# Layer 1 attention: query norm moved into the exponential's scale, a ones column in the values, row-wise value products, and an output projection by head groups in native fp32

## The chip, the cores and the metric

The kernel runs on all 8 NeuronCores of one Trainium2 chip. Each core works on its own 128 rows of the output, with the same program and the same weights, and no core sends anything to another. The metric is the device time in microseconds of the slowest core. TensorE (PE) multiplies matrices, VectorE (DVE), ScalarE (ACT) and GpSimd (POOL) work on elements, and SyncE (SP) issues the DMA transfers of the weights.

## The reference, cut to what matters

Two decoder layers on `x` (1, 1024, 1024) float32. Layer 0 is a retention and dilated attention mixer and a squared-ReLU MLP; the change leaves its arithmetic alone. Layer 1, where the change is, starts with sliding-window attention (window 128, 16 query heads, 4 key and value heads, head size 64, a learned sink for each query head):

```python
def swa_mixer(h, positions, w_qkv, b_qkv, w_out, q_gain, k_gain, sinks):
    proj = h @ w_qkv + b_qkv
    q, k, v = jnp.split(proj, cuts, axis=-1)
    q = rope(rmsnorm(to_heads(q, 16), q_gain), positions, 16, 500000.0)
    k = rope(rmsnorm(to_heads(k, 4), k_gain), positions, 16, 500000.0)
    o, _ = banded_attn(q, k, to_heads(v, 4), 127, sinks)   # softmax, sink added to the denominator
    return from_heads(o) @ w_out
...
x = x + swa_mixer(rmsnorm(x, norm_mix[1]), ...)
h = rmsnorm(x, norm_mlp[1])
x = x + jnp.square(jax.nn.relu(h @ mlp_w_up[1])) @ mlp_w_down[1]
```

## The kernel before

**Tiles and loops.** Layer 0 is computed for two tiles of 128 tokens, the core's own (tile 7) and the one ahead of it (tile 6), because layer 1 attends over both. Layer 1's queries, output projection and MLP are computed for tile 7 alone. The MLP of layer 0 is a loop over 16 pieces `j` (`up0`, `down0`), the MLP of layer 1 a loop over 8 pieces (`up1`, `down1`).

**Weights.** All weights come as chunks of 128x2048 floats (1 MB). SP issues them in the order of the list `STREAM` into six raw buffers (line 403); the transfer into a raw buffer waits until the chunk six places earlier has been split, and SP waits in order, so one late buffer holds up all later chunks. A split makes two fp32r parts of a chunk: ACT copies it rounded into `W_hi` (line 953), DVE subtracts (line 1318), and for some chunks POOL takes the last 768 columns of the subtraction (line 1830). `W_hi` and `W_lo` have four slots, given out in the order of `W_NAMES`; `after(name)` is the chunk that takes over the slot of `name`. A product is made of three fp32r matmuls (`three`, lines 418 to 420): hi by hi, hi by lo, lo by hi.

**Order.** Every engine has its own hand-written list of work, and semaphores tie the lists together. An engine that waits holds up everything behind it on its list. At the seam between the layers:

- PE: `finished` for the last pieces of layer 0, `project1` for keys and values of tile 7 (KV, 7), queries of heads 0 to 7 (Q, 0), (KV, 6), queries of heads 8 to 15 (Q, 1), with transposes of normed keys and queries (`turn_keys1` line 826, `turn_queries1` line 819) between them. Then, for each group `g` of four heads, `scores1` (line 842), `turn_probs1` (line 854, eight transposes), `values1` (line 864). When all four groups are done, the output projection: `added` for chunks OB0 and OB1, `finished` for OB2 and OB3. Then `up1`.
- DVE: bias, then for queries and keys alike `head_norm1`: sum of squares (line 1696), request to POOL for the power -1/2 (line 1837), gain, product with the inverse root (line 1706), rope (lines 1395 to 1399). `maxima1` adds the mask and takes row maxima (line 1729), `normalise1` divides the 128x1024 probabilities of a group by their sums (line 1746), `out1_lo` makes the low part of the output. Between these stand the splits of Q0 to Q3 and OB0 to OB3.
- ACT: squares, copies out of PSUM, `probs1` (line 1249: exponentials with the sum of each row as accumulated output), `probs_T1` (line 1256), `out1` (line 1260), and its halves of the same splits.

In `values1` the values are the stationary operand and the turned probabilities (128x256) the moving one, so that the output comes out already turned for the projection.

Of the kernel before, what the change touches and what calls it, by code (L numbers as in the profile page):

```python
# [7 lines left out]
class Steps:  # L8
# [9 lines left out]
    def wait(self):  # L18
# [3 lines left out]
P = 128  # L22
# [3 lines left out]
OWN = 2  # L26
# [13 lines left out]
N0, N1 = 16, 8  # L40

# [4 lines left out]
           + [n for j in range(N0 + 1) for n in (["UA%d" % j] if j < N0 else []) + (["DA%d" % (j - 1)] if j else [])]  # L46
           + ["KV0", "KV1", "Q0", "Q1", "Q2", "Q3"]
# [6 lines left out]
W_AT = [(w - 2 * (w >= WI["EV0"]) - 2 * (w >= WI["Q2"])) % W_SLOTS for w in range(len(W_NAMES))]  # L54
# [19 lines left out]
         + [("KV", 7), ("Q", 0), ("KV", 6), ("Q", 1)])  # L74
# [17 lines left out]
ALONE = ["EV0", "EV1", "OA0", "OA1", "OA2", "OA3", "UA0", "UA1", "DA0", "UA2"] + W_NAMES[WI["Q0"]:]  # L92
# [16 lines left out]
def build_program(nc):  # L109
# [22 lines left out]
    with ctx:  # L132
# [52 lines left out]

        raw23 = place("raw23", v_at, [P, 2, CHUNK])
# [24 lines left out]
        ss1, rh1 = bst_cols[:, 0:QH + 8], bst_cols[:, QH + 8:2 * QH + 16]  # L211

# [42 lines left out]
        Gkv = place("Gkv", lo_at + 6144, [P, OWN, 512])  # L255
        Gq = place("Gq", lo_at + 10240, [P, D])
        k1n = place("k1n", lo_at + 14336, [P, OWN, KVH, 2, HD])
        q1n = place("q1n", lo_at + 18432, [P, QH, HD])
# [3 lines left out]
        m1_hi = place("m1_hi", hi_at + 20480, [P, KD, P], f32r)  # L262
        m1_lo = place("m1_lo", hi_at + 4096, [P, KD, P], f32r)
# [27 lines left out]
        def gemm_bank(n):  # L291
            return ps[:, 6 + n % 2 if beside_scores(n) else n % GB, :]

# [22 lines left out]
        b_added, l1_sq, k1_ready, q1_ready, t1_done, t1_copied = [  # L316
            sem(n) for n in ("b_added", "l1_sq", "k1_ready", "q1_ready", "t1_done", "t1_copied")]
        z_done, z_max, z_exp, z_ready, zT_done, zT_copied, zv_done, m1_hi_done, m1_ready = [
            sem(n) for n in ("z_done", "z_max", "z_exp", "z_ready", "zT_done", "zT_copied", "zv_done", "m1_hi_done", "m1_ready")]
# [19 lines left out]
        ADDED = ["OA0", "OA1"] + ["DA%d" % j for j in range(N0 - 2)] + ["OB0", "OB1"] + \  # L339
# [4 lines left out]
        for names, banks_done in ((("OA2", "OA3"), ACC_OA), (("DA%d" % (N0 - 2), "DA%d" % (N0 - 1)), ACC_DA), (("OB2", "OB3"), ACC_OB)):  # L344
            for n in names:
                CHUNK_USED[n] = (acc_done, banks_done)
# [6 lines left out]
        def bank_read(n):  # L353
            name, k = GEMMS[n]
            if name == "Y":
                return y_lo, k + 1
            if name in ("KV", "Q"):
                return b_added, n - GI[("KV", 7)] + 1
            return g_act, sum(g[0] != "Y" for g in GEMMS[:n + 1])
# [9 lines left out]
        def after(name):  # L369

            w = WI[name] + W_SLOTS
            return W_NAMES[w] if w < len(W_NAMES) else None
# [4 lines left out]
        def _(sp):  # L377
            sp.dma_start(param[:, :], param_in).then_inc(param_full, 16)
            for r, name in enumerate(STREAM):
                q = RAW_BEFORE[r]  # L380
                if q is not None:

                    before = STREAM[q]
                    if before[:2] == "XT":
                        sp.wait_ge(xt_lo, KD * (int(before[2]) + 1))
                    elif before[:2] == "XS":
                        sp.wait_ge(xs_sq, int(before[2]) + 1)
                    else:
                        sp.wait_ge(w_lo_dve, WI[before] + 1)
                        sp.wait_ge(w_lo_pool, POOL_TURN[WI[before]])  # L390
# [22 lines left out]
        def _(pe):  # L413
# [8 lines left out]
            def chunk(name):  # L422

                pe.wait_ge(w_lo_dve, WI[name] + 1)
                pe.wait_ge(w_lo_pool, POOL_TURN[WI[name]])

            def pair(name, a, b):
                s = at_chunk(name)
                return W_hi[:, s, a:b], W_lo[:, s, a:b]
# [381 lines left out]
            project1(("KV", 7), ("KV0", "KV1"), 1, True, after_half)  # L811
            project1(("Q", 0), ("Q0", "Q1"), 1, True)
            pe.wait_ge(nT_lo, 8)
            project1(("KV", 6), ("KV0", "KV1"), 0, False)

            def turn_queries1(i):
                pe.wait_ge(q1_ready, i + 1)
                for c in range(4):
                    last = nc.tensor.transpose(ps[:, 6 + i, P * c:P * (c + 1)],
                                               q1n[:, 8 * i + 2 * c:8 * i + 2 * c + 2, :].rearrange("p a d -> p (a d)"), ident)  # L820
# [9 lines left out]
            turn_keys1(1, 1)  # L830
            project1(("Q", 1), ("Q2", "Q3"), 1, True, lambda d: d == KD - 2 and turn_queries1(0))
            turn_keys1(0, 2)

            def scores1(g):
                b = 2 * (g % 2)
# [10 lines left out]
            def turn_probs1(g):  # L846

                pe.wait_ge(z_ready, g + 1)
# [9 lines left out]
            def values1(g):  # L858
# [7 lines left out]
                last.then_inc(zv_done, 1)  # L866


            pe.wait_ge(t1_copied, 3)
            pe.wait_ge(b_added, 4)  # L870
            scores1(0)
            scores1(1)
            turn_queries1(1)

# [4 lines left out]
            for g in range(1, KVH):  # L879
                turn_probs1(g)  # L880
                values1(g - 1)
            values1(KVH - 1)
            pe.wait_ge(z_max, KVH)
            def mixed1(k, i):
                return m1_hi[:, k, :], m1_lo[:, k, :]

            for c in range(2):
                pe.wait_ge(m1_ready, c + 1)
                added("OB%d" % c, lambda k, i: mixed1(2 * c + k, i), 1, 0, c == 0)
            pe.wait_ge(m1_ready, 3)  # L890
            finished(("OB2", "OB3"), lambda k, i: mixed1(4 + k, i), (0,), 0, lambda: pe.wait_ge(m1_ready, 4),
                     lambda n, k: norm_turn(4, 1, 4, 0) if (n, k) == (1, 3) else None)

# [47 lines left out]
        def _(act):  # L941
# [3 lines left out]
            def split(name):  # L945
# [7 lines left out]
                A(W_hi[:, W_AT[w], :], src, ACT.Copy).then_inc(w_hi, 1)  # L953
# [221 lines left out]
            def mean_square_x(n, i):  # L1175
                act.wait_ge(x_added, 2 * n + 2)
                A(junk[:, i, :], X[:, i, :], ACT.Square, scale=1.0 / 32, accum_out=mn[:, n:n + 1]).then_inc(n_sq, 1)
# [18 lines left out]
            for j in range(N0):  # L1196
# [11 lines left out]
                if 1 <= j < N0 - 1:  # L1208
                    split(after("DA%d" % (j - 1)))
            norm_hi(2, 4, H_hi[:, :, P:2 * P])  # L1210
            split("Q0")
            norm_hi(3, 6, H_hi[:, :, 0:P])
            act.dma_start(gB[:, :], gains_in[2]).then_inc(g_full, 16)
            split("Q1")
            mean_square_x(2, 1)
            mean_square_x(3, 0)


            def squares1(n, dst, src):
                act.wait_ge(b_added, n)  # L1220
                A(dst, src, ACT.Square, scale=1.0 / 8).then_inc(l1_sq, 1)

            def copy_queries1(i):
                act.wait_ge(t1_done, 2 * i + 2)
# [6 lines left out]
            squares1(1, junk[:, 0, 256:512], Gkv[:, 1, 0:256])  # L1231
            split("Q2")
            squares1(2, junk[:, 1, 0:512], Gq[:, 0:512])
            split("Q3")
            copy_keys1(1, 1)
            squares1(3, junk[:, 0, 0:256], Gkv[:, 0, 0:256])
            copy_queries1(0)
            copy_keys1(0, 3)
            squares1(4, junk[:, 1, 512:1024], Gq[:, 512:1024])
# [18 lines left out]
            def out1(g):  # L1258
                act.wait_ge(zv_done, g + 1)
                A(m1_hi[:, 2 * g:2 * g + 2, :], ps[:, 6 + g % 2, 0:256].rearrange("p (j n) -> p j n", j=2), ACT.Copy).then_inc(m1_hi_done, 1)  # L1260

            probs1(0)
            copy_queries1(1)
# [4 lines left out]
            for g in range(KVH):  # L1268
                probs_T1(g)
# [732 lines left out]
```

## Time and profile before

| | us |
|---|---|
| median of 3 runs (615.07, 616.73, 678.76) | 616.73 |
| the profiled execution's own time | 615.13 |
| its span, slowest of 8 cores (core 7) | 612.2 |
| spans of the 8 cores | 609.2 to 612.2 |

Some 3 us lie around the span. The page's busy shares are PE 93%, DVE 63%, ACT 52%, POOL 30%. All times below are from the start of the span of core 7. A row of a timeline gives start, duration, engine, line, operation, output and inputs, a count, and in brackets how long the engine had been idle before it and what it had waited for.

### The profile page before, as it was taken

To read this page: it belongs to the slowest core of one execution; us is meant where nothing else is said; L and a number is where in the kernel's file an instruction comes from. 1 tells how busy PE (TensorE), PEld (TensorE's weight loads), DVE (VectorE), ACT (ScalarE), POOL (GpSimd) and SP (SyncE) were. 2 spreads that over 40 slices of the span, in tenths; PEclk is the share of its full clock that TensorE was granted. 3 is DMA by queue.
4 is the path that set the end of the run, shared out by engine and by line. 5 is a ranking of instruction groups with operands and counts; after the bars stand their busy time and mean duration, and the time that the engine had idled before them with its cause. 6 is when DMAs were issued, how large, how long until landed. Compare 5 with 4: busy or idle time off the path is not lost.

```text
span 612.1 us, 8882 instructions; the slowest of 8 cores (609.2 to 612.2 us)
## 1 busy us (share of the span) xinstructions
PE 571.1 (93%) x3608; PEld 483.2 (79%) x3608; DVE 383.4 (63%) x576; ACT 317.9 (52%) x394; POOL 181.3 (30%) x95
## 2 busy tenths in 40 slices
PE   1999999999998999899999999999996698999996
PEld 1889899888875788799999899899774466787875
DVE  6577637468838545577343333443678967979884
ACT  5684655403544664365443443443354575777662
POOL 2403993314321000026556466465213000000000
PEclk9999999999998999999999999999999699999999
DMA  8877434330413207499845635635354436999980
GB/s 267 302 243 258 146 139 149 126 138 2 137 70 136 72 29 218 152 305 346 276 181 196 210 146 206 207 140 209 133 172 137 138 127 177 306 337 344 343 290 34
DMA packets 17031, 115.43 MB, mean 189 GB/s; under 512 B 2016, under 2 KB 2272, under 8 KB 3552
## 3 DMA queue, kind: packets, MB, share of 16 engines
q1 hardware_dynamic: 15552, 108.98, 52.4%
q10 hardware_dynamic: 1440, 5.90, 3.0%
q8 instruction: 28, 0.46, 0.3%
q14 instruction: 11, 0.09, 0.0%
HBM read 114.35 MB, written 0.52 MB: 188 GB/s over the span
## 4 chain that ended last, share of the span: by engine, by line
PE 65%; DVE 15%; POOL 6%; ACT 5%; DMA 5%; issue 4%; SPq 0%; ACTq 0%; DVEq 0%
PE ps L418 19%; PE ps L420 19%; PE ps L419 19%; DVE W_lo L1318 7%; DMA raw<-w_in 4%; ACT W_hi L953 3%; POOL W_lo L1830 2%; PE ps L670 2%; PE ps L655 1%; PE ps L643 1%; POOL st L1837 1%; DMA raw<-xs_in 1%; PE ps L730 1%; PE ps L477 1%; DVE Z L1729 1%
## 5 line engine op out<-in xcount | busy, mean ns | idle before, releaser
L1318 DVE TENSOR_TENSOR W_lo<-raw,W_hi 128x2048 fp32r<-128x2048 f32 (+1 forms) x95 | 185.3, 1971 | 88.2 <-ACT W_hi L953 88.0
L953 ACT ACTIVATE W_hi<-raw 128x2048 fp32r<-128x2048 f32 x95 | 179.4, 1910 | 67.8 <-PE ps L420 33.2
L1830 POOL TENSOR_TENSOR W_lo<-raw,W_hi 128x768 fp32r<-128x768 f32 x45 | 132.4, 2948 | 188.9 <-ACT W_hi L953 188.9
L418 PE MATMUL ps<-W_hi,hT_hi 128*128 128x512 f32 (+1 forms) x256 | 95.3, 372 | 14.0 <-DVE hT_lo L1326 13.4
L420 PE MATMUL ps<-W_hi,hT_lo 128*128 128x512 f32 (+1 forms) x256 | 92.3, 361 | 0.0
L419 PE MATMUL ps<-W_lo,hT_hi 128*128 128x512 f32 (+1 forms) x256 | 92.3, 361 | 0.0
L418 PE MATMUL ps<-W_hi,a_hi 128*128 128x512 f32 x192 | 76.1, 396 | 3.6 <-DVE a_lo L1797 3.5
L419 PE MATMUL ps<-W_lo,a_hi 128*128 128x512 f32 x192 | 74.9, 390 | 0.0
L420 PE MATMUL ps<-W_hi,a_lo 128*128 128x512 f32 x192 | 74.8, 390 | 0.0
L418 PE MATMUL ps<-H_hi,W_hi 128*128 128x256 f32 x256 | 72.4, 283 | 0.0
L420 PE MATMUL ps<-H_hi,W_lo 128*128 128x256 f32 x256 | 72.4, 283 | 0.0
L419 PE MATMUL ps<-H_lo,W_hi 128*128 128x256 f32 x256 | 72.4, 283 | 0.0
L418 PEld LDWEIGHTS ps<-W_hi,hT_hi 128*128 128x128 f32 x256 | 49.4, 193 | 25.6 <-issue 19.6
L1837 POOL TENSOR_TENSOR st<-st 128x8 f32<-128x8 f32 (+3 forms) x21 | 31.1, 1483 | 98.2 <-DVE st L1333 98.1
L420 PEld LDWEIGHTS ps<-W_hi,hT_lo 128*128 128x128 f32 x256 | 49.3, 193 | 7.2
L419 PEld LDWEIGHTS ps<-W_lo,hT_hi 128*128 128x128 f32 x256 | 49.5, 193 | 5.8
L418 PEld LDWEIGHTS ps<-H_hi,W_hi 128*128 128x128 f32 x256 | 49.1, 192 | 0.8 <-issue 0.2
L419 PEld LDWEIGHTS ps<-H_lo,W_hi 128*128 128x128 f32 x256 | 49.1, 192 | 0.6
L420 PEld LDWEIGHTS ps<-H_hi,W_lo 128*128 128x128 f32 x256 | 49.1, 192 | 0.0
L418 PEld LDWEIGHTS ps<-W_hi,a_hi 128*128 128x128 f32 x192 | 36.1, 188 | 13.0 <-DVE a_lo L1797 5.5
L420 PEld LDWEIGHTS ps<-W_hi,a_lo 128*128 128x128 f32 x192 | 36.1, 188 | 7.7
L418 PE MATMUL ps<-W_hi,H_hi 128*128 128x512 f32 x96 | 39.0, 406 | 2.6 <-DVE W_lo L1318 0.9
(203 smaller groups left out, 860.7 us busy)
## 6 DMA issues: line engine op xcount, KB each, us to landing
raw<-w_in SPq DMA_DIRECT2D x92, 1024.0 KB, 6.4
raw<-xs_in SPq DMA_DIRECT2D x7, 1024.0 KB, 7.0
raw<-xt_in SPq DMA_DIRECT2D x3, 1024.0 KB, 8.0
nlm<-nlm_in ACTq DMA_DIRECT2D x2, 1024.0 KB, 6.3
gB<-gains_in ACTq DMA_DIRECT2D x3, 512.0 KB, 3.2
raw<-xt_in SPq DMA_DIRECT2D x2, 512.0 KB, 8.5
X<-xs_in ACTq DMA_DIRECT2D x1, 1024.0 KB, 8.5
bias<-bias_in ACTq DMA_DIRECT2D x1, 768.0 KB, 6.3
```

The lines of the kernel that those rows point to most:

```text
L418: mm(o, a[0], b[0], start=first, stop=False)
L419: mm(o, a[0], b[1], start=False, stop=False)
L420: return mm(o, a[1], b[0], start=False, stop=last)
L477: last = nc.tensor.transpose(ps[:, 4 + j % 2, P * m:P * (m + 1)], kn[:, j % 2, P * m:P * (m + 1)], ident)
L643: last = mm(ps[CQ * j:CQ * (j + 1), 2 * ((w + 1) % 2) + e, P * at:P * (at + m)], qT0[r, j, i, c, :], kT0[r, tiles[at]:tiles[at] + m, j, :] ...
L655: last = nc.tensor.transpose(ps[:, 4 + u % 2, P * k:P * (k + 1)], Pm[u % P_BUFS][:, P * k:P * (k + 1)], ident)
L670: last = mm(o[HD * e:HD * (e + 1), CQ * c0:CQ * c1], V[:, tile, HD * (2 * p + e):HD * (2 * p + e + 1)], PT0[i][:, c0:c1, e, k, CQ * p:CQ * ...
L730: last = nc.tensor.transpose(banks(bank, 2)[:, P * d:P * (d + 1)], xn[:, i, P * d:P * (d + 1)], ident)
L953: A(W_hi[:, W_AT[w], :], src, ACT.Copy).then_inc(w_hi, 1)
L1318: E.tensor_tensor(W_lo[:, s, c], raws[RAW_AT[RI[name]]][:, c], W_hi[:, s, c].bitcast(f32), ALU.subtract).then_inc(w_lo_dve, 1)
L1830: E.tensor_tensor(W_lo[:, s, c], raws[RAW_AT[RI[name]]][:, c], W_hi[:, s, c].bitcast(f32), ALU.subtract).then_inc(w_lo_pool, 1)
L1837: E.tensor_tensor(dst, dst, neghalf[:, 0:dst.shape[-1]], ALU.pow).then_inc(pow_done, 1)
```

## The change

- **Queries.** The inverse root of the query norm is no longer multiplied into the queries. Gain and rope factors are put together into a table `qtab` once, early in layer 0; queries are roped unnormed in place. The inverse root goes into the row maxima (one 128x4 product for each group) and, negated (`nrh1`), into the exponential as its scale for each row. The gain of the unrotated dimensions goes into the key gain.
- **Values.** The values of each head get a 65th column of ones, so that a value product gives the sum of the probabilities too; the exponentials no longer accumulate. In `values1` the turned probabilities (128x128 for a head) are now stationary and the values (65 columns) moving; `normalise1` divides the 128x256 output of a group, read from PSUM, in place of the 128x1024 probabilities. The divided output is turned by two transposes (`turn_out1`) and copied (`out1`).
- **Output projection.** OB0 to OB3 are not split any more: `project_out1(g)` multiplies the plain fp32 output of group `g` by the raw chunk OB`g`, four 512-column fp32 matmuls for each group, between the attention work of the groups. Their raw buffers are let go by those matmuls.
- **Order and places.** Q0 and Q1 are streamed and split during pieces 9 and 10 of layer 0's MLP (POOL taking its part) into two extra slots; (Q, 0) is projected ahead of the keys. UB0a and UB0b, the first chunks of layer 1's MLP, are split during the attention, UB1a and UB1b at its end. Keys and values get their biases in separate instructions.

```diff
-           + ["KV0", "KV1", "Q0", "Q1", "Q2", "Q3"]
+              + (["Q0"] if j == EARLY + 2 else ["Q1"] if j == EARLY + 3 else [])]
+           + ["KV0", "KV1", "Q2", "Q3"]
...
-         + [("KV", 7), ("Q", 0), ("KV", 6), ("Q", 1)])
+         + [("Q", 0), ("KV", 7), ("KV", 6), ("Q", 1)])
...
 (SP, before a transfer into a raw buffer)
+                    elif before[:2] == "OB":
+                        sp.wait_ge(*CHUNK_USED[before])
...
 (PE)
+            project1(("Q", 0), ("Q0", "Q1"), 1, True, after_half)
+            project1(("KV", 7), ("KV0", "KV1"), 1, True)
+            pe.wait_ge(nT_lo, 8)
+            project1(("KV", 6), ("KV0", "KV1"), 0, False, lambda d: d == 4 and turn_queries1(0))
+            project1(("Q", 1), ("Q2", "Q3"), 1, True, lambda d: d == 2 and turn_keys1(1, 1))
             turn_keys1(0, 2)
...
             def values1(g):
-                for e in range(2):
+                for n in range(4):
                     for k in range(2):
-                        last = mm(ps[HD * e:HD * (e + 1), 6 + g % 2, 0:256], Gkv[:, k, 256 + HD * g:256 + HD * (g + 1)],
-                                  PT_1[:, g % 2, 512 * k + 256 * e:512 * k + 256 * (e + 1)], start=k == 0, stop=k == 1)
+                        at = 512 * k + 256 * (n % 2) + P * (n // 2)
+                        last = mm(ps[:, 6 + g % 2, (HD + 1) * n:(HD + 1) * (n + 1)], PT_1[:, g % 2, at:at + P], V1[:, k, g, :],
+                                  start=k == 0, stop=k == 1)
+            def turn_out1(g):
+                pe.wait_ge(o_normed, g + 1)
+                for c in range(2):
+                    last = nc.tensor.transpose(ps[:, 6 + g % 2, P * c:P * (c + 1)], o1n[:, g % 2, P * c:P * (c + 1)], ident)
+            def project_out1(g):
+                pe.wait_ge(m1_ready, g + 1)
+                raw_wait(pe, "OB%d" % g)
+                for c in range(2):
+                    for k in (2 * g, 2 * g + 1):
+                        if (g, c, k) == (KVH - 1, 1, KD - 1):
+                            norm_turn(4, 1, 4, 0)
+                        w = 1024 * (k % 2) + 512 * c
+                        last = mm(ps[:, 2 + c, :], m1[:, k, :], raws[RAW_AT[RI["OB%d" % g]]][:, w:w + 512],
+                                  start=k == 0, stop=k == KD - 1)
...
+            scores1(0)
             pe.wait_ge(b_added, 4)
-            scores1(0)
             scores1(1)
             turn_queries1(1)
-
             pe.wait_ge(t1_copied, 4)
             scores1(2)
             turn_probs1(0)
             scores1(3)
+            values1(0)
+            turn_probs1(1)
+            turn_out1(0)
+            values1(1)
+            pe.wait_ge(z_max, 3)
+            project_out1(0)
+            for g in range(2, KVH):
                 turn_probs1(g)
+                turn_out1(g - 1)
+                values1(g)
+                project_out1(g - 1)
+            turn_out1(KVH - 1)
+            project_out1(KVH - 1)
...
 (ACT)
+            squares1(b_added, 1, sqq[0][:, :], Gq[:, 0:512])
             copy_queries1(0)
+            squares1(kb_added, 1, sqk[:, 1, :], Gk[:, 1, :])
+            copy_keys1(1, 2)
+            squares1(kb_added, 2, sqk[:, 0, :], Gk[:, 0, :])
+            split("UB0a")
+            split("UB0b")
             copy_keys1(0, 3)
+            squares1(b_added, 4, sqq[1][:, :], Gq[:, 512:1024])
+            copy_queries1(1)
...
-                    last = A(Z[g % 3][:, c], Z[g % 3][:, c], ACT.Exp, scale=-1.0, bias=negm[:, h:h + 1], accum_out=den[:, h:h + 1])
+                    last = A(Z[g % 3][:, c], Z[g % 3][:, c], ACT.Exp, scale=nrh1[:, h:h + 1], bias=negm[:, h:h + 1])
...
             probs1(0)
             probs1(1)
+            probs_T1(0)
+            probs1(2)
+            out1(0)
+            probs_T1(1)
+            probs1(3)
+            out1(1)
+            probs_T1(2)
+            out1(2)
+            probs_T1(3)
+            split("UB1a")
+            out1(3)
+            split("UB1b")
...
 (DVE)
             add_bias(GI[("Q", 1)], Gq[:, 512:1024], 2)
-            queries1(1, lambda: maxima1(0))
+            queries1(1)
+            maxima1(0)
+            scale1 = query_squares(1)
             maxima1(1)
+            query_scale(1, scale1)
+            split("UB0a")
+            maxima1(2)
             normalise1(0)
-            split("OB0")
-            split("OB1")
-            maxima1(2)
+            maxima1(3)
             normalise1(1)
-            maxima1(3)
+            split("UB0b")
             normalise1(2)
             normalise1(3)
+            split("UB1a")
```

## Rows read from the trace of the kernel before

**Rows 1.** The page, part 2: granted TensorE clock in 40 equal slices, tenths.

```profile
PEclk9999999999998999999999999999999699999999
```

**Rows 2.** Windows: stretch and length, busy PE, PEld, DVE, ACT, POOL, clock, DMA share, GB/s.

```profile
441.00:470.00 29.00, 25.16 (x116) 19.46 (x116) 22.07 (x42) 14.15 (x17) 5.35 (x5) 1.00 0.49 163
470.00:498.00 28.00, 19.27 (x102) 12.77 (x101) 23.34 (x66) 20.89 (x49) 2.01 (x1) 0.76 0.22 75
498.00:511.00 13.00, 11.35 (x52) 8.79 (x50) 9.33 (x9) 5.22 (x5) 0.00 (x0) 1.00 0.80 258
511.00:522.00 11.00, 10.44 (x46) 7.80 (x47) 8.33 (x10) 7.77 (x8) 0.00 (x0) 1.00 0.40 153
522.00:594.00 72.00, 69.94 (x317) 56.84 (x316) 63.68 (x38) 53.12 (x38) 0.00 (x0) 1.00 1.00 336
```

**Rows 3.** Chain of waits, 440 to 512: start, duration on the chain, what.

```profile
462.88 0.74 DVE Gkv L1691
...
470.33 0.70 DVE st L1696
...
477.22 1.23 DVE Z L1746
478.44 4.40 DVE W_lo L1318 x2
...
493.61 1.90 ACT W_hi L953
```

**Rows 4.** Timeline of PE, 446 to 512.

```profile
448.10 0.47 PE L418 MATMUL ps<-W_hi,H_hi 128*128 128x512 f32 x1 [0.91 <-issue]
...
468.43 0.65 PE L826 MATMUL ps<-const,k1n 128*128 128x128 f32 x4 [1.18 <-DVE k1n L1719]
469.77 2.10 PE L842 MATMUL ps<-kT,qT 64*128 64x256 f32 x16 [0.69 <-ACT kT L1229]
...
493.62 1.09 PE L854 MATMUL ps<-const,Z 128*128 128x128 f32 x8 [0.35 <-DVE Z L1746]
494.65 1.09 PE L864 MATMUL ps<-PT,Gkv 128*64 128x256 f32 x8
...
497.50 0.50 PE L418 MATMUL ps<-W_hi,m_hi 128*128 128x512 f32 x1
...
509.92 0.40 PE L420 MATMUL ps<-W_hi,m_lo 128*128 128x512 f32 x1
```

**Rows 5.** Windows: one piece of layer 0's MLP, columns as in rows 2.

```profile
415.90:427.10 11.20, 11.20 (x74) 10.24 (x74) 4.37 (x4) 4.95 (x4) 6.32 (x2) 1.00 0.56 196
```

**Rows 6.** Timeline of DVE, 471 to 485.

```profile
471.74 0.42 DVE L1729 CUSTOM_DVE_ANT_0 Z<-ps,swm 128x256 f32<-128x256 f32 x1
...
473.43 0.17 DVE L1736 TENSOR_TENSOR st<-st,param 128x4 f32<-128x4 f32 x1
...
484.46 0.16 DVE L1736 TENSOR_TENSOR st<-st,param 128x4 f32<-128x4 f32 x1
```

**Rows 7.** Timeline of ACT, 473 to 492.

```profile
473.73 0.19 ACT L1245 ACTIVATE st<-st 128x4 f32<-128x4 f32 x1
...
475.70 0.19 ACT L1249 ACTIVATION_READ_ACCUMULATOR Z<-Z,st 128x1 f32 x1
...
480.90 1.02 ACT L1256 ACTIVATE PT<-ps 128x1024 f32<-128x1024 f32 x1 [1.80 <-PE ps L854]
...
491.21 0.36 ACT L1260 ACTIVATE m_hi<-ps 128x256 fp32r<-128x256 f32 x1
```

**Rows 8.** Timeline of POOL: the power request for the second half of the queries.

```profile
471.31 2.01 POOL L1837 TENSOR_TENSOR st<-st 128x8 f32<-128x8 f32 x1 [4.44 <-DVE st L1333]
```

**Rows 9.** Chain of waits, 120 to 132 (layer 0's retention): start, duration, what.

```profile
120.11 0.23 PE ps L420
...
121.69 1.34 PE ps L498 x12
```

**Rows 10.** Timeline of ACT, layer 1's MLP: the last of its waits for a chunk.

```profile
590.62 1.92 ACT L953 ACTIVATE W_hi<-raw 128x2048 fp32r<-128x2048 f32 x1 [0.51 <-DMA raw<-w_in]
```

More of the change, by code:

```diff
@@ L51, with slot_of @@
 WI = {n: i for i, n in enumerate(W_NAMES)}
-W_AT = [(w - 2 * (w >= WI["EV0"]) - 2 * (w >= WI["Q2"])) % W_SLOTS for w in range(len(W_NAMES))]
+def slot_of(w):
+    n = W_NAMES[w]
+    if n[:2] == "OB":
+        return None
+    if n in ("Q0", "Q1"):
+        return W_SLOTS + int(n[1])
+    return (w - 2 * (w >= WI["EV0"]) - (w > WI["Q0"]) - (w > WI["Q1"])) % W_SLOTS
+W_AT = [slot_of(w) for w in range(len(W_NAMES))]
+SPLITS = [sum(at is not None for at in W_AT[:w + 1]) for w in range(len(W_NAMES))]
 W_BEFORE = [max([q for q in range(w) if W_AT[q] == W_AT[w]], default=None) for w in range(len(W_NAMES))]
@@ L337, in build_program @@
         CHUNK_USED["RG0"], CHUNK_USED["XF0"] = (rg0_used, 1), (xf0_used, 1)
-        ADDED = ["OA0", "OA1"] + ["DA%d" % j for j in range(N0 - 2)] + ["OB0", "OB1"] + \
+        ADDED = ["OA0", "OA1"] + ["DA%d" % j for j in range(N0 - 2)] + ["OB0", "OB1", "OB2"] + \
                 ["DB%d%s" % (j, h) for j in range(N1 - 1) for h in "ab"]
@@ L369, in after @@
         def after(name):
[L371 to L372 removed]
+            return next((n for w, n in enumerate(W_NAMES) if w > WI[name] and W_AT[w] == W_AT[WI[name]]), None)
         block = ctx.enter_context(nc.Block())
@@ new lines, in query_squares, with query_scale @@
+            def query_squares(i):
+                c = slice(8 + 8 * i, 16 + 8 * i)
+                step.did(E.tensor_reduce(ss1[:, c], sqq[i][:, :].rearrange("p (h d) -> p h d", h=8), AX.X, ALU.add))
+                step.wait()
+                ask(rh1[:, c], ss1[:, c])
+                return asked[0]
+            def query_scale(i, turn):
+                dve.wait_ge(pow_done, turn)
+                step.did(E.tensor_scalar(nrh1[:, 8 * i:8 * i + 8], rh1[:, 8 + 8 * i:16 + 8 * i], -1.0, None, ALU.mult))
@@ L1717, in keys1 @@
+                step.did(rope_first(k1n[:, i, :, 0, :], FAR + i, KVH))
                 step.wait()
@@ L1732, in maxima1 @@
                 c = slice(4 * g, 4 * g + 4)
+                step.wait()
+                step.did(E.tensor_tensor(negr[:, c], negr[:, c], rh1[:, 8 + 4 * g:12 + 4 * g], ALU.mult))
                 step.wait()
@@ L1779, in _ @@
             normalise1(3)
-            for g in (1, 2):
-                out1_lo(g)
-                split("OB%d" % (g + 1))
-            out1_lo(KVH - 1)
-            for c in range(2):
-                split(after("OB%d" % c))
-            add_sums(4, 1, 0, ACC_OB - 1, norm=2, between=lambda c: c == 1 and norm_lo(4, 4, H1_hi[:, :, :], H1_lo[:, :, :], 0))
+            split("UB1a")
+            add_sums(4, 1, 2, ACC_OB - 1, norm=2, between=lambda c: c == 1 and norm_lo(4, 4, H1_hi[:, :, :], H1_lo[:, :, :], 0))
@@ L1788, in _ @@
             norm_lo(4, 4, H1_hi[:, :, :], H1_lo[:, :, :], 1)
-            split(after("OB2"))
-            split(after("OB3"))
+            split("UB1b")
             inverse_square(4)
@@ L1884, in _ @@
                     split(after("DA%d" % (j - 1)))
-            for n in (2, 3):
-                power(rn[:, n:n + 1])
+                if j in (EARLY, EARLY + 1):
+                    split("Q%d" % (j - EARLY))
+            power(rn[:, 2:3])
+            power(rh1[:, 8:16])
+            power(rn[:, 3:4])
             power(rh1[:, 4:4 + KVH])
-            power(rh1[:, 8:16])
             power(rh1[:, 0:KVH])
```

239 lines of the change are left out of this document (122 added, 117 removed).

## The prediction

> **What bounds the kernel now.** The page comes first: in 40 slices of 15.3 us the granted clock falls below 0.9 twice, to 0.8 in the 13th and to 0.6 in the 32nd, which is 474 to 490 [rows 1]; the larger fall lies at the seam between the layers, so I look there. The windows by stretch show it in numbers [rows 2]. From 441 to 470 (projections of layer 1) PE is busy 25.2 of 29 us, from 470 to 498 (attention) 19.3 of 28 at a mean clock of 0.76, from 498 to 511 (output projection) 11.4 of 13. Elsewhere PE is the bound: a piece of layer 0's MLP keeps it busy 11.2 of 11.2 us, with ACT at 5.0, DVE at 4.4 and POOL at 6.3 [rows 5]. In layer 1's MLP there is a second bound beside it: from 522 to 594 the DMA engines are busy all the time at 336 GB/s [rows 2], and ACT begins to wait for chunks, 0.51 us before the last of these waits ends [rows 10].
>
> The chain of waits through the seam [rows 3] shows what the attention waits for: the keys' chain on DVE, then dividing the probabilities (1.23), then two splits of OB0 and OB1 in a row (4.40) that stand on DVE's list ahead of the third maxima, then a split on ACT (1.90) ahead of the last copy of turned probabilities. These are what the change takes out.
>
> **The change part by part.** I walk the seam from 441, where (PE) the first projection of layer 1 starts in both kernels, to T, the end of the output projection: before, 509.92 + 0.40 = 510.3 [rows 4].
>
> *Early Q0 and Q1.* In each of pieces 9 and 10 ACT gets 1.9, DVE 1.5 and POOL about 3.2 us more (a split as in the same piece, halves of its ACT and POOL sums). In an 11.2 us piece that leaves ACT at 6.9, DVE at 5.9, POOL at 9.5 [rows 5]: PE covers it, I cost it at nothing. Were POOL 1.8 us slower yet, up to 2 us a piece would show. The eight small operations for `qtab`, some 0.2 each [rows 6], stand ahead of DA0's split, whose product comes a whole 11.2 us piece later: nothing. The DMA of the two chunks falls into a stretch with a share of 0.56 [rows 5].
>
> *Projections to first scores.* (Q, 0) no longer waits 0.91 for its split [rows 4]. The four projections of 24 matmuls at 0.23 [rows 9] end near 464.8. The keys of tile 6 decide when the scores start. Before, their bias ended at 462.88 + 0.74 = 463.6 [rows 3] and their transposes started at 468.43 [rows 4], 4.8 later, with query work in between. Now the bias (keys alone) comes after the first keys' chain at about 460.6, their square waits on ACT's list behind the copy of the first keys (461.8), and reduce, power, gain, product, rope and copy take 3.4: ready at 465.2, transposes and copy 1.3, first scores at 466.5 against 469.77 [rows 4]. 3.3 us earlier.
>
> *To the third maxima.* Scores 1.05 (eight matmuls took 2.10) [rows 4]; maxima of a group 1.9 (471.74 to 473.43 + 0.17) [rows 6], 2.1 with the new 128x4 product; then the squares' sum 0.7 [rows 3] and the request 0.15, maxima again 2.1, the negated scale 0.2 (POOL's power of 2.0 [rows 8] is hidden behind those maxima; without that cover it would cost up to 2), one split UB0a 2.2 (half of 4.40) [rows 3], maxima 2.1. From 466.5 that is 10.6: third maxima end at 477.1, against 484.46 + 0.16 = 484.6 [rows 6]. 7.5 us earlier: one split less there, and the division of 1.23 gone.
>
> *To the first piece of the projection.* ACT's list sets it: exponentials of the third group 1.8 (four took 473.73 to 475.89 with the reads of accumulated sums; without them some 0.1 each less), output copy 0.4, copy of turned probabilities 1.0 [rows 7], then the second group's values. These are 8 products, now with 65 columns and 128-column weights, in place of 4 with 256. Nearest rows: eight records of 128x256 took 1.09 [rows 4], twelve records of 128 columns with a full 128x128 weight 1.34, 0.112 each, two records to a product [rows 9]. Sixteen records are at most 16 x 0.112 = 1.8 and, at 65 of 128 columns, at least 0.9; I take 1.1, columns being fewer than in any of these. Ends: 481.3.
>
> *The projection.* Split: 48 matmuls x 0.23 = 11.0 [rows 9]. Native: 16 products of 512 columns, no row of before has that form. From the twelve records: 2 x 0.112 for 128 columns, four times that for 512, 0.9 each, 14.3 in all. From the half-wide ones: four products of 256 columns in 1.09 [rows 4], 0.55 for 512, 8.7 in all; but their operations stand in pairs of half the array. I take 14.3, 3.6 a group, from the row with the full array. The Trainium skill, page "FP8 and Floating Point Precision", section "TensorE Precision Notes", says that true fp32 takes four passes through the array; by it native costs 4/3 of three split products, 14.6, an estimate; PE work is added, not saved.
>
> Between the groups PE has: eight transposes 0.9, two 0.3, then it waits for output copy 0.4 and probability copy 1.0, values 1.1, hops 0.2: 3.9 each, twice; before the last group 0.7; within it, for the residual and norm on DVE that the before also shows, 1.1. T = 481.3 + 14.3 + 2 x 3.9 + 0.7 + 1.1 = 505.2, 5.1 earlier than 510.3. Before, the projection could start only when all groups were through, at 497.5 [rows 4].
>
> *Clock.* This sum is at the full clock, 2.4 GHz. Before, the mean was 0.76 in 470 to 498, after PE had idled [rows 2]. With the new order PE still idles about a third of 465 to 482, but in shorter pieces. Both ends: nothing, or 5 us when it runs at half, 1.2 GHz, from 472 to 487. I put 1.0.
>
> *Layer 1's MLP.* UB1a can be transferred only when OB0 has been multiplied, and so on to DB0b after OB3, at T. From T on 27 of 32 chunks have to come, at 1.05 MB/336 GB/s = 3.12 us each: 84.2, plus some 2 from issue to landing, T + 86. Before, the last landed near 594.5, T + 84.2, after a stretch at 0.40 share [rows 2]. So the stream is 2 us later against T; PE on the other hand need not wait for the splits of UB1a and UB1b, 1 us. I put 0.5 on the loss side. ACT's split of UB1a stands ahead of the last output copy: its chunk is issued near 485, should land by 492 and be split by 497, and that copy is due at 499.5, so it costs nothing while that margin of 2 us holds.
>
> Sum: -5.1 + 1.0 + 0.5 = -3.6 on the profiled execution's 615.13: 611.5. That execution lies 1.6 below the median of the runs shown, 616.73, and at the lowest of them.
>
> **The rivals.**
>
> *The stream takes it all.* If the weights of layer 1's MLP bound its end fully (waits on chunks grow from the start), the end follows the last landing: T + 86 against T + 84.2, and a DMA rate 3% lower adds 2.5 more. Then -5.1 + 1 + 4.3: 615.3, no change. For it: share 1.00 over 72 us [rows 2]. Against: ACT waited only half a us at a time [rows 10].
>
> *Half clock through the projection* (the other side). If the gaps of 2 us between the groups keep the clock at half from 472 to T, the native products double (+14.3), and the transposes, values and scores behind them add some 5: T near 525, 631 in all. It decides against the change from about 4 us of lost clock on. For it: the mean of 0.76, in a stretch 69% busy [rows 2]. Against: the projections around it, 87% busy, ran at full. The Trainium skill, page "TensorE: Matmul & The Clock Gate", section "HAM oscillation — how this bites in real kernels", tells that idle gaps in a stream of matmuls bring the half clock back again and again; the trace agrees in that stretch alone.
>
> *Native fp32 is cheaper than I price it.* At 8.7 in place of 14.3, with no clock loss: T near 499.6, and -10.2 in all: 605.
>
> *The change doesn't shorten the chain:* ACT's new list (UB0a, UB0b ahead of the second keys' copy, the squares behind copies) holds the scores back by what was saved, 3.3 us: 614.8.
>
> **How the numbers follow.** Forecast 0.50, its own range 608.5 to 614; stream 0.18; native cheaper 0.10; chain not shorter 0.12; half clock for part or all of the projection 0.10. A run of this kernel can tell about 2%, 12 us, from no change. Over 2% faster needs 604 or less, only the far end of the cheap rival: 0.07. Over 2% slower needs 629, only the full half-clock case: 0.05. Within: 0.88. The range, 605 to 619, leaves out the far end of these two.
>
> **What would show each step.** First scores near 466.5; third maxima ending near 477; a native product of 512 columns near 0.9; the first of them near 481 and T near 505; the clock in 470 to 498 above 0.76; DMA share near 1.0 from T on and ACT's waits for chunks at the end over 0.5 us. Wrong if T comes after 510, if pieces 9 and 10 of layer 0's MLP leave PE idle, or if the MLP takes over 104 us from T to the end of the span (before 101.9).

## The result, and the profile after

The changed kernel takes **620.53 us** (median of 5 runs, 620.16 to 622.22) against 616.73 before (median of 5 runs, 615.07 to 678.76), 1.0062 of it: slower, by less than 2%. One die of a chip can get a lower granted clock in parts of every kernel and then sets the whole time: without two runs of before that stand out (632.16 and 678.76 us) the ratio is 1.0084, 95% interval 1.0066 to 1.0103, and on the chips of the experiments, where it is the rule (mean clock 0.94 to 0.96 on that die, 0.97 to 0.99 on the other), what an edit does is read from the other die's cores. The forecast was 611.5, range 605 to 619. The slowest core's span goes from 612.2 to 618.3 us. Three points of each core's PE timeline divide it: the first projection matmul of layer 1 (the seam), the first native product of the output projection, and T, where the last one ends. Times count from the seam; over the 8 cores of each profiled execution:

| | before | planned | after | after, core 1 (slowest) |
|---|---|---|---|---|
| seam, from the span's start | 438.7 to 441.1 | 441.1 | 438.7 to 444.0 | 444.0 |
| first scores | +28.7 | +25.4 | +25.4 | +25.4 |
| first product of the projection | +55.8 to 56.4 | +40.2 | +41.4 to 43.5 | +41.9 |
| from there to T | 12.8 | 23.9 | 28.8 to 29.8 | 29.8 |
| T | +68.6 to 69.2 | +64.1 (65.1 with the clock) | +70.2 to 72.3 | +71.7 |
| from T to the end of the span | 101.8 to 102.4 | 102.4 | 100.8 to 103.5 | 102.6 |

The scores start as early as planned; the loss lies between the first value products and T. The page of after has the granted clock, the DMA share and the GB/s in 40 slices of 15.5 us:

```profile
PEclk9999999999998999999999999999999879999999
DMA  8867533330312306399845636746250116999980
GB/s 239 297 191 263 207 144 137 136 137 1 137 69 91 116 10 230 138 299 356 292 167 178 231 138 229 287 174 234 96 171 0 67 71 221 319 344 346 346 327 35
```

The one deep fall of [rows 1], 0.6 in the 32nd slice, has become 0.8 and 0.7 in the 32nd and 33rd, 479 to 510. That looks like less, but it now covers the projection. The windows of core 1 (columns as in rows 2) answer to [rows 2]:

```profile
444.00:473.00 29.00, 27.13 (x135) 21.58 (x135) 19.84 (x57) 13.84 (x18) 8.89 (x5) 1.00 0.27 91
473.00:485.00 12.00, 8.02 (x62) 6.54 (x62) 9.09 (x40) 9.89 (x21) 1.64 (x1) 0.98 0.01 1
485.00:501.00 16.00, 14.54 (x56) 8.94 (x56) 3.73 (x7) 2.10 (x4) 0.00 (x0) 0.80 0.18 67
501.00:516.00 15.00, 12.17 (x42) 6.01 (x40) 4.72 (x7) 5.88 (x6) 0.00 (x0) 0.89 0.38 140
516.00:597.00 81.00, 77.40 (x347) 62.09 (x348) 67.53 (x45) 55.13 (x41) 0.00 (x0) 1.00 0.97 329
```

From 473 to 485 PE is busy 8 of 12 us. From 485 to 516 it is busy 26.7 of 31 and nothing else is (DVE 8.5, ACT 8.0): PE, with ACT's copies in its gaps, sets the end there, at a clock of 0.80 and 0.89. Its timeline on core 1 answers to [rows 4]:

```profile
469.44 2.10 PE L870 MATMUL ps<-kT,qT 64*128 64x256 f32 x16 [0.69 <-ACT kT L1282]
...
478.62 2.00 PE L893 MATMUL ps<-V,PT 128*128 128x65 f32 x16 [1.50 <-ACT PT L1308]
...
483.44 2.69 PE L893 MATMUL ps<-V,PT 128*128 128x65 f32 x16 [1.39 <-ACT PT L1308]
485.93 4.67 PE L912 MATMUL ps<-raw,m 128*128 128x512 f32 x8
490.43 1.04 PE L882 MATMUL ps<-const,Z 128*128 128x128 f32 x8
...
493.14 2.20 PE L893 MATMUL ps<-V,PT 128*128 128x65 f32 x16 [1.46 <-ACT PT L1308]
495.14 5.18 PE L912 MATMUL ps<-raw,m 128*128 128x512 f32 x8
500.15 1.04 PE L882 MATMUL ps<-const,Z 128*128 128x128 f32 x8
...
502.80 2.00 PE L893 MATMUL ps<-V,PT 128*128 128x65 f32 x16 [1.39 <-ACT PT L1308]
504.63 5.35 PE L912 MATMUL ps<-raw,m 128*128 128x512 f32 x8
509.82 0.38 PE L900 MATMUL ps<-const,o1n 128*128 128x128 f32 x2
510.67 2.84 PE L912 MATMUL ps<-raw,m 128*128 128x512 f32 x6 [0.47 <-ACT m L1312]
...
514.73 1.02 PE L912 MATMUL ps<-raw,m 128*128 128x512 f32 x2
```

L893 are the value products, L912 the projection: two records to a product, so a piece of four products has eight. The same work, eight records, takes 4.67, 5.18 and 5.35, and ahead of each group's value products PE idles 1.4 to 1.5 us until ACT has copied the turned probabilities. Taken singly, most records of a piece start 0.43 or 0.85 apart, the two levels of the clock (2.4 and 1.2 GHz). ACT's list on core 1 shows the way to the first piece (to [rows 7]):

```profile
479.73 0.21 ACT L1297 ACTIVATE st<-st 128x4 f32<-128x4 f32 x1 [1.16 <-DVE st L1826]
479.84 2.06 ACT L1301 ACTIVATE Z<-Z,st 128x256 f32<-128x256 f32 x4
482.09 0.38 ACT L1312 ACTIVATE m<-ps 128x256 f32<-128x256 f32 x1 [0.18 <-PE ps L900]
482.37 1.02 ACT L1308 ACTIVATE PT<-ps 128x1024 f32<-128x1024 f32 x1
```

The third maxima end at 479.7, 35.7 after the seam (planned 36.0). The exponentials of a group take 2.17 with the small operation ahead of them (479.73 to 479.84 + 2.06), as before (2.16 [rows 7]).

### The profile page after: what moved, and what is told of

Same layout as the page of the kernel before. It is cut to its first block, busy times and chain, and to the rows that moved or that the text cites. A ratio compares the mean times of both kernels' runs of the same rounds, so it can differ in the third digit from the quotient of the medians.

```text
span 618.3 us, 8910 instructions; the slowest of 8 cores (611.7 to 618.3 us)
## 1 busy us (share of the span) xinstructions
PE 578.9 (94%) x3632; PEld 486.4 (79%) x3632; DVE 380.3 (61%) x579; ACT 310.1 (50%) x374; POOL 190.3 (31%) x97
## 4 chain that ended last, share of the span: by engine, by line
PE 67%; DMA 9%; DVE 9%; POOL 6%; ACT 5%; issue 3%; SPq 0%; ACTq 0%; DVEq 0%
PE ps L448 19%; PE ps L450 18%; PE ps L449 18%; DMA raw<-w_in 8%; DVE W_lo L1368 3%; POOL W_lo L1913 3%; PE ps L912 3%; ACT W_hi L1003 2%; PE ps L700 2%; PE ps L893 1%; DMA raw<-xs_in 1%; PE ps L685 1%; PE ps L673 1%; POOL st L1920 1%; PE ps L760 1%
## 5 line engine op out<-in xcount | busy, mean ns | idle before, releaser
L1368 DVE TENSOR_TENSOR W_lo<-raw,W_hi 128x1280 fp32r<-128x1280 f32 (+1 forms) x91 | 182.7, 2022 | 81.9 <-ACT W_hi L1003 81.9
L1003 ACT ACTIVATE W_hi<-raw 128x2048 fp32r<-128x2048 f32 x91 | 172.1, 1910 | 65.4 <-DMA raw<-w_in 35.9
L1913 POOL TENSOR_TENSOR W_lo<-raw,W_hi 128x768 fp32r<-128x768 f32 x47 | 139.4, 2975 | 184.8 <-ACT W_hi L1003 184.6
L1920 POOL TENSOR_TENSOR st<-st 128x8 f32<-128x8 f32 (+3 forms) x21 | 34.3, 1636 | 95.4 <-DVE st L1383 95.3
L449 PEld LDWEIGHTS ps<-W_lo,a_hi 128*128 128x128 f32 x192 | 36.1, 188 | 6.5
```

The costliest lines, as they stand in the source:

```text
L449: mm(o, a[0], b[1], start=False, stop=False)
L1003: A(W_hi_of[W_AT[w]], src, ACT.Copy).then_inc(w_hi, 1)
L1368: E.tensor_tensor(W_lo_of[s][:, c], raws[RAW_AT[RI[name]]][:, c], W_hi_of[s][:, c].bitcast(f32), ALU.subtract).then_inc(w_lo_dve, 1)
L1913: E.tensor_tensor(W_lo_of[s][:, c], raws[RAW_AT[RI[name]]][:, c], W_hi_of[s][:, c].bitcast(f32), ALU.subtract).then_inc(w_lo_pool, 1)
L1920: E.tensor_tensor(dst, dst, neghalf[:, 0:dst.shape[-1]], ALU.pow).then_inc(pow_done, 1)
```

## The experiments

They ran on other chips, where the kernel before takes 626 to 627 us, so the kernels of each set are compared with the kernel before on the same chip. Rows and times by core are of cores 4 to 7 in the first set and of cores 0 to 3 in the others, unless all cores are named. In the second and third set a ratio is that of the medians without executions over 1.5% above the fastest of their kernel, its interval comes from resampling these, and a time in us is the median of all executions.

**The theories.** *Half clock*: the gaps ahead of the value products bring the clock to 1.2 GHz, and the projection behind them runs at it. *Chain* (some expectations say *prices*): the work between the groups, on ACT and DVE and in the value products, is longer than planned, and the clock is only a sign of PE's waiting. *Stream*: the weights of layer 1's MLP come later and set the end.

### First set: both kernels again, the gaps filled, the order changed

**e1_before** and **e1_after** are the two kernels as they are.

> The kernel before, unchanged, for the spans of its cores in several executions. In the profile after the change the cores enter layer 1 between 438.7 and 444.0 us and their spans lie 611 to 620 us apart over five executions, while the one profile of before shows 438.7 to 441.1 and 609 to 612. Theory 'chance at the start': layer 0 is the same work in both kernels, so here too the cores' spans spread by 6 us or more within an execution and the slowest core is 3 us or more behind the median one. Theory 'the change widens it' (the chunks of Q0 and Q1 moved in the stream, or the stream after the projection): the spread within an execution stays at 3 to 4 us. Median against before: 1.000 either way.

> The changed kernel, unchanged, beside the kernel before in the same call. Ratio to before 1.008 again. From the first projection of layer 1 to the end of the output projection 71.6 us on most cores (70.1 to 72.2), against 68.4 to 69.2 before; the spread of the cores' spans tells, beside the run of before, whether the late start of layer 1 on some cores (444.0 and 442.8 in the first profile) is chance: then here it falls on other cores.

Measured: 1.0000 (0.9984 to 1.0016) and 1.0064 (1.0041 to 1.0087). The kernel before has T at +68.8 to 69.4 on all cores, the changed one at +70.1 to 75.2 (72.3 at most on cores 4 to 7); the loss repeats. The seam of the kernel before scatters here by 3.7 us over cores 4 to 7 (442.3 to 446.0), and in e3_before_fill below, which has the same layer 0, by 5.6 over cores 0 to 3 (438.6 to 444.2), so a late seam on one core is nothing that the change brings by itself.

**e1_fill** gives PE work in the gaps:

```diff
 def values1(g):
-    pe.wait_ge(zT_copied, g + 1)
     if g >= 2:
         pe.wait_ge(m1_ready, g - 1)
+    for _ in range(12):
+        nc.tensor.transpose(ps[:, 6 + g % 2, 384:512], ident, ident)
+    pe.wait_ge(zT_copied, g + 1)
```

> The changed kernel with twelve transposes of the identity (no result of theirs is used) on TensorE ahead of each group's value products, in the 1.4 us in which it waits for the copy of the turned probabilities. Theory 'half clock': those gaps bring the clock down to 1.2 GHz and the native products that follow take 0.85 a record in place of 0.43; filled, the clock stays at 2.4 GHz, the four pieces of the projection take 3.5 to 3.8 each instead of 4.5 to 5.2, and the seam, 71.6 us, comes to 66 to 69; the whole 2 to 5 us faster than the changed kernel. Theory 'prices' (value products at 0.112 a record and longer exponentials cost what is missing, the clock doesn't matter): the added work hides in the gaps or adds up to 1 us, seam 71.6 to 73.

Measured: 0.9996 (0.9974 to 1.0017), so some 4 us faster than the changed kernel, with work added. From the first product to T it takes 25.4 us on all cores (e1_after: 28.4 to 29.8), and T is at +67.0 to 67.6 on cores 4 to 7, as expected. On core 7, a window (columns as in rows 2) and PE's timeline (L890 is the fill, L914 the projection):

```profile
485.00:500.00 15.00, 14.85 (x88) 10.68 (x88) 3.73 (x7) 4.01 (x8) 0.00 (x0) 1.00 0.24 78
```

```profile
482.85 1.47 PE L890 MATMUL ps<-const 128*128 128x128 f32 x12
484.40 2.00 PE L895 MATMUL ps<-V,PT 128*128 128x65 f32 x16
486.24 3.65 PE L914 MATMUL ps<-raw,m 128*128 128x512 f32 x8
...
494.28 3.65 PE L914 MATMUL ps<-raw,m 128*128 128x512 f32 x8
...
502.25 3.65 PE L914 MATMUL ps<-raw,m 128*128 128x512 f32 x8
```

The pieces take 3.65 each. ACT and DVE do the same work as without the fill, and the value products start no earlier after their inputs; only the clock is another (1.00 in the windows of this core from 470 to 515; it is never at half there on seven of the eight cores). This decides for half clock as the larger part of the loss. It leaves the prices a smaller one: at full clock the stretch still takes 1.5 us more than the 23.9 planned, and two mis-sized value products lie in it (below).

**e1_order** puts real work into the later gaps: each group's projection piece goes ahead of a later group's value products.

```diff
+turn_probs1(2)
+turn_out1(1)
 pe.wait_ge(z_max, 3)
 project_out1(0)
-for g in range(2, KVH):
-    turn_probs1(g); turn_out1(g - 1); values1(g); project_out1(g - 1)
-turn_out1(KVH - 1)
-project_out1(KVH - 1)
+values1(2); turn_probs1(3); turn_out1(2); project_out1(1)
+values1(3); project_out1(2); turn_out1(3); project_out1(3)
```

> The changed kernel with another order on TensorE alone: the next group's probabilities and the last group's output are turned first, then a piece of the projection runs while ScalarE copies them, then the value products: P0, values 2, turns, P1, values 3, P2, turn, P3. Useful work stands in the gaps. Theory 'half clock': no gap longer than 0.5 us from P0 on, clock full, from the start of P0 to T 22 to 24 us in place of 28.7 to 29.8, seam 64 to 67 us, the whole 5 to 7 us faster than the changed kernel, so 0 to 2 us faster than before. Theory 'prices': only the gaps' own 2 x 1.4 us go, seam 68.5 to 69, whole 3 us faster than the changed kernel, 1 to 2 us slower than before.

Measured: 0.9983 (0.996 to 1.0005), at least as good as the fill. From the first product to T it takes 21.3 to 22.4 us on all cores, but T comes at +66.3 to 70.3, later than the 64 to 67 expected. PE's timeline on core 6, first and second group's value products, then the first two pieces:

```profile
476.89 2.69 PE L893 MATMUL ps<-V,PT 128*128 128x65 f32 x16 [1.50 <-ACT PT L1311]
...
483.01 2.05 PE L893 MATMUL ps<-V,PT 128*128 128x65 f32 x16 [1.39 <-ACT PT L1311]
484.86 1.92 PE L882 MATMUL ps<-const,Z 128*128 128x128 f32 x8
...
486.99 4.22 PE L912 MATMUL ps<-raw,m 128*128 128x512 f32 x8
...
494.22 3.60 PE L912 MATMUL ps<-raw,m 128*128 128x512 f32 x8
```

From the first piece on there is no gap up to the last piece, and the clock returns within the first. The two gaps ahead of groups 0 and 1 are still there, and eight transposes behind them take 1.92 in place of 1.04.

### Second set: the rest of the gaps, and the weight stream

**e2_ring** lets UB1a and UB1b land in the raw buffers that the splits of UB0a and UB0b give back, not in those that the projection reads:

```diff
+for r in range(RI["UB1a"], len(STREAM)):
+    RAW_AT[r] = (2, 3, 0, 1, 4, 5)[(r - LATE + 4) % 6]
```

> The changed kernel with one edit in its memory plan: from the chunk UB1a on, the six raw weight buffers are taken in another turn, so that UB1a and UB1b land in the buffers that the splits of UB0a and UB0b give back (in the changed kernel they land in those of OB0 and OB1, which only the projection gives back). Theory A (the loss is TensorE at half clock between the first projection piece and the end of the projection): this stretch stays at 28 to 30 us, the time from its end to the kernel's end goes from 102.5 to 101 or 102, and the kernel is 0 to 1.5 us faster than the changed one, still 1.003 to 1.008 of the kernel before. Theory B (the weight stream, held back by raw buffers that the projection still reads, sets the last stage): the time after the projection falls by 4 to 6 us, and the ratio to the kernel before goes to 0.998 or less.

Measured: 630.67 against 626.76, 1.0065 (1.003 to 1.009): by the whole time no gain over the changed kernel's 1.0064 in the first set, although the end comes 100.8 to 101.7 after T on cores 0 to 3 (after: 100.8 to 103.5 on all). The waits of ACT in the last stage say what happened: for weights it waits 1.8 us before (core 1, three times), 10.3 us in eleven waits after, and none here. But of those 10.3 us PE sees little: from T on, PE on core 1 idles 4.7 us before, 5.2 after and 3.3 here. The stream is late as the rival had it, and costs 1 to 2 us on this core, not the 4 that would have decided.

**e2_order_fill** is e1_order with e1_fill's transposes ahead of groups 0 and 1 alone.

> The kernel of e1_order (each projection piece of a head group ahead of that group's successor's value products) with 12 more transposes of the identity on TensorE, into PSUM columns that nothing reads, in each of the two gaps of 1.4 to 1.5 us ahead of the value products of groups 0 and 1. It computes the same. Theory A (idle time ahead of the value products halves the clock): half clock from the scores to the end of the projection falls from 13 to 29 us in e1_order to under 10 us, the end of the projection comes 3 to 5 us earlier after the stage's start (63 to 66 us in place of 66 to 70), and the ratio to the kernel before is 0.990 to 0.995. Theory B (the chain of exponentials, copies and maxima sets these steps, and the clock does not matter to it): the end of the projection stays where e1_order has it, ratio 0.998 to 1.000. A rival within A: the end of the projection comes earlier but the last stage waits for its weights, so its 102.5 us grow by as much and the ratio stays at 0.996 to 1.000.

Measured: 623.23, 0.9940 (0.985 to 0.996). Core 1's windows (from 470 to 515) and its pieces:

```profile
470.00:485.00 15.00, 13.67 (x103) 11.21 (x104) 11.47 (x44) 11.71 (x25) 1.64 (x1) 1.00 0.01 1
485.00:500.00 15.00, 14.41 (x67) 8.73 (x65) 4.44 (x8) 4.10 (x6) 0.00 (x0) 1.00 0.41 141
500.00:515.00 15.00, 13.64 (x55) 9.10 (x56) 7.53 (x11) 6.41 (x7) 0.00 (x0) 1.00 0.73 222
```

```profile
483.84 3.60 PE L914 MATMUL ps<-raw,m 128*128 128x512 f32 x8
487.28 1.90 PE L895 MATMUL ps<-V,PT 128*128 128x65 f32 x16
...
490.44 3.60 PE L914 MATMUL ps<-raw,m 128*128 128x512 f32 x8
493.88 1.90 PE L895 MATMUL ps<-V,PT 128*128 128x65 f32 x16
495.61 3.65 PE L914 MATMUL ps<-raw,m 128*128 128x512 f32 x8
```

On seven of eight cores the clock is 1.00 in all three windows, and T lies at +63.9 on five of them, in the lower part of what was expected. Order and clock together thus bring T 6 to 8 us down from the first profile's +70.2 to 72.3, with the changed kernel's own work on ACT and DVE.

**e2_order_ring** and **e2_order_ring_fill** add the turn of the buffers to e1_order and to e2_order_fill.

> The kernel of e1_order with the other turn of the raw buffers of e2_ring. Theory A (e1_order is still bound by TensorE up to the end of the projection): 0 to 1.5 us faster than e1_order, ratio to the kernel before 0.996 to 0.998. Theory B (once the projection ends earlier, the last stage is bound by the weight stream): 3 us or more faster than e1_order, ratio 0.993 or less, and the time from the end of the projection to the end falls from 102.5 to under 100.

> All three edits: the order of e1_order, the turn of the raw buffers of e2_ring, and the 12 idle transposes ahead of the value products of groups 0 and 1. If both the clock and the stream cost time here, their gains add: end of the projection 63 to 66 us after the stage's start, 101 us or less from there to the end, ratio to the kernel before 0.988 to 0.994. If only the clock does, it equals e2_order_fill within 1 us; if only the stream does, it equals e2_order_ring.

Measured: 0.9984 (0.995 to 1.001), and 0.9934 (0.990 to 0.9995) at 622.98 us. With all three, T is at +63.9 and the end 100.9 to 101.1 later on cores 0 to 3 (e2_order_fill there: 101.1 to 104.0). The gain from the stream is seen between these points, but not in the whole time, which cores 4 to 7 set and where 1 us is within the scatter. The slowest of cores 0 to 3 shows it: 607.5 us (606.8 to 609.2) against 610.5 (610.2 to 611.8) in e2_order_fill and 614.6 (612.9 to 616.5) in the kernel before, medians without the executions that the ratios leave out. There the turn of the buffers is worth 3 us and all three edits 7.

### Third set: the best one again, and the fill without the change

**e3_all** is e2_order_ring_fill, **e3_after** the changed kernel, **e3_before_fill** the kernel before with the twelve transposes ahead of the value products of all four groups.

> The kernel of e2_order_ring_fill once more, with more rounds, beside the changed kernel on the same chip. Theory A (half clock from the first value products to the end of the projection, and to a smaller part the weight stream, are what the changed kernel lost): the end of the projection 63 to 65 us after the stage's start, 101 us from there to the end, 0.990 to 0.995 of the kernel before and 1.0 to 1.6 per cent below the changed kernel. Theory B (the earlier gain was that of a lucky chip): 0.997 to 1.003 of the kernel before.

> The changed kernel as it is, on the same chip as e3_all: 1.005 to 1.010 of the kernel before, 70 to 72 us from the stage's start to the end of the projection on most cores.

> The kernel before with 12 transposes of the identity, which nothing reads, ahead of the value products of each of its four head groups; it computes the same. It asks whether the fill helps by itself. Theory A (in the kernel before, the chain through VectorE and ScalarE sets these steps, and its TensorE waits; only the order of the change put TensorE on the path): 68 to 70 us from the stage's start to the end of the projection as without the fill, ratio 0.998 to 1.003, although its half-clock time between these points falls. Theory B (half clock cost the kernel before as much, so that the fill is worth 4 us anywhere): 64 to 66 us, ratio 0.992 to 0.995.

Measured: 0.9956 (0.991 to 0.998), 1.0094 (1.004 to 1.012) and 1.0078 (1.005 to 1.011). The first is 623.87 us against 632.32 of the changed kernel, 0.986 (0.981 to 0.992): it beats both kernels, the one before by 2.6 us, less than the 3 to 6 that was expected. On cores 0 to 3 its T is at +64.4 to 64.7, as expected, and the end 101.6 to 102.6 later, a little more than the 101 expected; the slowest of these cores takes 614.2 us, 618.4 in the kernel before and 623.8 in the changed one. The changed kernel has T at +71.1 to 74.6 on all cores, more than the 70 to 72 expected.

The fill in the kernel before missed both theories' numbers: T goes from +68.8 to 69.4 (e1_before) to +72.1 to 73.6, 4 us later, and the clock is not raised: between the seam and T it is at half for 10 to 17 us by core, as in e1_before. PE's timeline on core 1 (L862 is the fill):

```profile
485.47 2.77 PE L862 MATMUL ps<-const 128*128 128x128 f32 x12
...
490.28 1.47 PE L862 MATMUL ps<-const 128*128 128x128 f32 x12
...
493.63 1.47 PE L862 MATMUL ps<-const 128*128 128x128 f32 x12
...
496.06 1.53 PE L862 MATMUL ps<-const 128*128 128x128 f32 x12
```

It adds 7.2 us of PE work in places that the next group's transposes already filled: [rows 4] show 0.35 us of idle time ahead of the last of these and none ahead of the values that follow. So the fill is worth nothing in itself: in these runs it paid where it stood in a gap of its own length and work at half clock followed on the path. Whether a full clock would help the kernel before stays untested, as this fill did not give it one.

## Why the prediction was wrong, point by point

**Held.** The early Q0 and Q1 cost nothing: the pieces of layer 0's MLP take 11.22 us in both kernels [rows 5]. The scores start 3.3 us earlier; the third maxima end at +35.7 (36.0). Native products at full clock: eight records start to start 483.84 to 487.28, 3.44 for four products, 0.86 each where I took 0.9. That is near the upper end of the bounds: the rival of cheap products falls, and for layer 1's projection native fp32 is more PE work than the split one (13.8 against 11.0). The four passes of the Trainium skill ("FP8 and Floating Point Precision", section "TensorE Precision Notes") would make it 14.6, an estimate; the runs show 13.8, a product taking 3.7 times one split matmul of 0.23 [rows 9].

**The step that failed: the clock, put at 1.0 with bounds of 0 to 5.** I looked for lost clock only ahead of the projection, 472 to 487, and reasoned that shorter pieces of idle time would spare it. On core 1 the three pieces take 4.50, 5.01 and 5.19 from start to the next instruction, 4.4 us more than 3 x 3.44, and the value products ahead of the first two (2.49 and 2.00 to the next start) 0.8 more than 1.84 each: 5.2 us. That is the mechanism of the rival given 0.10, at about a quarter of its price of 19: the clock falls for part of each piece and comes back inside it, not from 472 to T. What the trace of before could have told: the clock there fell in a stretch 69% busy [rows 2], and my own plan had PE wait 1.4 us ahead of the values between the groups, with PE's longest work right behind. The sign that I named for the clock, above 0.76 in 470 to 498, came true on core 1 (0.88): a mean over a stretch does not tell whether the work at half clock stands on the path.

That the old kernel lost little by its half clock hid the risk. In its first profile the time at half clock between the seam and T runs from 10 to 17 us by core, and T stays within 0.7 us; in e1_before it is the same, within 0.6 us. DVE and ACT set the steps there [rows 3]. The change takes those waits away and puts PE on the path, so the same clock now costs time. That the kernel before would gain nothing at full clock is argued from these rows; no run shows it.

The Trainium skill, page "TensorE: Matmul & The Clock Gate", section "HAM oscillation — how this bites in real kernels", describes a kernel whose wait after each burst of matmuls brings the half clock back for the next burst. These runs agree: pieces of 4.67 to 5.35 with the gaps, 3.60 to 3.65 without. There each wait, for a DMA, is longer than the burst of some 2 us ahead of it; here the idle times ahead of the value products were 1.4 to 1.5 us, shorter than the work between them.

**The term that was mis-sized: value products at 1.1, bounds 0.9 to 1.8.** They took 1.73 to 1.84 at full clock, start to next start (493.88 to 495.61 in e2_order_fill, 484.40 to 486.24 in e1_fill). That is 0.11 a record, what 128 columns cost in [rows 9], though only 65 move. Every record has its own weight load of 128 columns, and in e2_order_fill on core 1 these loads follow one another without a gap (fifteen in 1.75 us from 487.28), where the 512-column products leave 0.24 us between two; that the loads set the price is argued from this, not tried. Three groups on the path, 0.7 each: 2.2 us. The exponentials, 1.8 planned, took 2.17: with a scale for each row and without accumulated sums they are no shorter, 0.4 us on the path once.

**The sum on core 1.** T at +71.7 against 65.1 planned with the clock: 6.6 late, of which 4.2 is clock (5.2 less 1.0) and 2.2 value products; the exponentials (+0.4), the shorter native products (-0.5) and small terms make up the rest. From T to the end, 102.6 against 102.4: 0.2. The seam, 2.9 later on the slowest core than before: not part of any step. The layer-0 pieces are equal in length and kernels with the old layer 0 show as wide a scatter of it on other chips, but what sets it was not tried. Profiled execution and span stand 0.9 closer than before (620.27 to 618.3, 615.13 to 612.2). 6.6 + 0.2 + 2.9 - 0.9 = 8.8, from 611.5 to 620.3.

**The other rivals.** *The stream takes it all*: the sign that it named came (ACT's waits 1.8 to 10.3 us), its price didn't, 1 to 2 us on core 1 in place of 4.3, and 3 on the slowest of cores 0 to 3 once the projection ends earlier. *The chain not shorter*: no, the scores were 3.3 us earlier.

## What to carry to other kernels

When a change removes the waits that set a stretch, ask at which clock the engine that is next on the path will run there: a half clock that costs little under one bound is paid in full under another. Where PE will be the bound, order its list so that long products stand in the gaps in which it waits for another engine's copy (here a piece of the projection ahead of the next values was worth 5 us, and dummy transposes in two remaining gaps some 3 more), and count gaps in the plan, not only their sum. Work put where there is no gap is paid for: 7.2 us added to the kernel before cost it 4.

## What the runs showed of the hardware that was not expected

- Sixteen fp32 records with a 128x128 stationary operand take 1.73 to 1.84 us with 65 moving columns, 0.11 each, the price of 128 columns [rows 9]; fewer moving columns bought nothing here.
- Four exponentials of 128x256 with the small one ahead of them take 2.17 us with a per-row scale and no accumulated sum, and 2.16 with accumulation and a constant scale (473.73 to 475.70 + 0.19 [rows 7]): leaving the sums out, together with the new scale, saved ACT nothing; the two were not tried apart.
- Within one piece of four products the clock can be at either level: 3.44 us at the full one, 4.50 to 5.19 where it fell, never the 6.9 (twice 3.44, an estimate) that the half clock would take throughout.
